# Sparse attention inside a hybrid decoder trunk: sign-flipped logits, reciprocals spread by two products, the mask's last operation on ScalarE, and the first pair's filling products moved to its first steps

**Profile.** One profiled execution on the slowest core, in us unless ns is written; L12 is line 12 of the kernel. 1 busy time (PEld: TensorE's weight loads), 2 busy tenths in 40 slices (PEclk: granted clock), 3 DMA queues, 4 the chain that ended last, 5 costly groups with the idle time before them and its releaser, 6 DMA issues.

```text
span 1067.4 us, 14745 instructions
## 1 busy us (share of the span) xinstructions
PE 985.2 (92%) x5706; PEld 800.3 (75%) x5706; DVE 679.1 (64%) x1190; ACT 458.8 (43%) x780; POOL 272.2 (25%) x199
## 2 busy tenths in 40 slices
PE   4997789989999899689999877999999999999997
PEld 3885669968877677467777565888888888888885
DVE  5313769997969688973555462467358575789252
ACT  6323552244433324334454564344337272766121
POOL 1310203201233322313132285121232131306200
PEclk8998999989999999989999998999999999999999
DMA  8251101200132223101010244222221111012152
GB/s 252 63 72 44 41 1 41 60 20 21 39 90 80 80 89 119 41 25 31 25 53 18 100 168 142 113 81 98 75 64 51 48 42 58 20 39 99 60 197 80
DMA packets 71740, 75.83 MB, mean 71 GB/s; under 512 B 5065, under 2 KB 58361, under 8 KB 71673
## 3 DMA queue, kind: packets, MB, share of 16 engines
q1 hardware_dynamic: 70400, 73.30, 21.9%
q10 hardware_dynamic: 1272, 1.62, 1.3%
HBM read 58.13 MB, written 16.25 MB: 70 GB/s over the span
## 4 chain that ended last, share of the span: by engine, by line
PE 81%; DVE 8%; ACT 5%; issue 3%; POOL 1%; DMA 1%; ACTq 0%; DVEq 0%; SPq 0%; POOLq 0%
PE ps L1586 23%; PE ps L1588 22%; PE ps L1587 22%; PE ps L1833 3%; PE ps L1817 2%; PE ps L1674 2%; DVE prob L1369 1%; PE ps L1676 1%; PE ps L1675 1%; ACT relu L862 1%; PE ps L1769 1%; DVE rank L1332 1%; DVE rank L1331 1%; DMA small<-in_gate_b 1%; POOL score L693 1%
## 5 line engine op out<-in xcount | busy, mean ns | idle before, releaser
L1586 PE MATMUL ps<-hH,wH 128*128 128x512 f32 x384 | 158.1, 412 | 16.7 <-DVE qkL L1357 11.6
L1230 DVE TENSOR_SCALAR_CACHE_REDUCE junk<-score,cand 128x384 bf16<-128x384 f32 (+2 forms) x192 | 169.6, 942 | 1.2
L1588 PE MATMUL ps<-hH,wL 128*128 128x512 f32 x384 | 151.8, 395 | 0.0
L1587 PE MATMUL ps<-hL,wH 128*128 128x512 f32 x384 | 151.4, 394 | 0.0
L613 POOL TENSOR_TENSOR wL<-raw,wH 128x1024 fp32r<-128x1024 f32 x32 | 77.2, 2417 | 155.6 <-ACT wH L769 155.6
L1586 PEld LDWEIGHTS ps<-hH,wH 128*128 128x128 f32 x384 | 73.2, 191 | 36.2 <-issue 22.3
L1586 PE MATMUL ps<-h1H,w_slot_H 128*128 128x512 f32 x256 | 99.8, 390 | 0.0
L1588 PE MATMUL ps<-h1H,w_slot_L 128*128 128x512 f32 x256 | 99.6, 389 | 0.0
L1587 PE MATMUL ps<-h1L,w_slot_H 128*128 128x512 f32 x256 | 99.6, 389 | 0.0
L1588 PEld LDWEIGHTS ps<-hH,wL 128*128 128x128 f32 x384 | 73.0, 190 | 16.0
L1587 PEld LDWEIGHTS ps<-hL,wH 128*128 128x128 f32 x384 | 73.4, 191 | 13.0
(11 more groups left out here) (242 smaller groups left out, 2197.2 us busy)
## 6 DMA issues: line engine op xcount, KB each, us to landing
raw<-in_even_w_in SPq DMA_DIRECT2D x32, 512.0 KB, 4.0
xt<-in_x SPq DMA_DIRECT2D x16, 512.0 KB, 5.6
raw<-in_odd_w_in SPq DMA_DIRECT2D x16, 512.0 KB, 3.9
gate_d<-gst SPq DMA_DIRECT2D x16, 256.0 KB, 2.3
raw_row<-in_even_w_out SPq DMA_DIRECT2D x8, 512.0 KB, 3.5
x_d<-xt SPq DMA_DIRECT2D x8, 512.0 KB, 2.6
raw_row<-in_odd_w_out SPq DMA_DIRECT2D x8, 512.0 KB, 3.3
xt<-x_d SPq DMA_DIRECT2D x8, 512.0 KB, 5.0
```

The source lines that it names most:

```text
L1230: return steps(dve.tensor_scalar(junk1[:, j % 3, 0:(qb + 1) * P], score_of(qb), threshold, None, op, ALU.add, accum_out=dst[:, j:j + 1]))
L1586: pe.matmul(dst, lH, rH, start=k == 0, stop=False)
L1587: pe.matmul(dst, lH, rL, start=False, stop=False)
L1588: return pe.matmul(dst, lL, rH, start=False, stop=k == nk - 1)
```

**Timings so far.**

- time of the kernel, median of 3 runs: 1071.03 us (1069.59 to 1071.83)
- the profiled execution's own time: 1069.15 us, span 1067.4 us
- TensorE busy: 985.2 us, 92% of the span
- VectorE, ScalarE, GpSimd busy: 679.1, 458.8, 272.2 us
- chain that ended last: PE 81%, DVE 8%, ACT 5%, issue 3%
- TensorE busy from 440 to 450 us, from 450 to 460 us: 6.88 and 6.27 of 10 us (VectorE 8.92 and 8.93)
- TensorE busy from 470 to 480 us: 5.94 of 10 us, mean granted clock 0.66 of full speed
- TensorE busy from 480 to 500 us, from 500 to 560 us: 20.00 of 20 us, 59.74 of 60 us
- TensorE busy from 620 to 660 us: 29.97 of 40 us

**Computes.**

```
q, k, v: 1024 tokens, 8 heads of 64; query blocks of 128 tokens
score[t, s] = sum_h w[t, h] * relu(q_idx[t, h] . k_idx[s])      # causal
idx    = the 256 keys with the largest score of each query
logits = q . k / sqrt(64) + bias(t - s)          # bias by distance, per head
logits = -inf where a key is not among idx or is later than t
p      = softmax(logits)
a_out  = (p @ v) * silu(gate)
```

**Patch.** The logits, the bias and the mask change sign, so that `masked` takes a minimum and the exponential uses scale -1 with this minimum as its bias; the negation of the maximum on VectorE (line 1375) is gone. The reciprocals are no longer copied over 64 columns on VectorE and transposed: two matmuls read them broadcast against the identity. The last operation of a mask (line 1334) becomes an activation on ScalarE, `finish_mask`, at the end of ScalarE's step; the next mask waits for it before it overwrites `rank`. On GpSimd the `low` of a weight column waits, in the steps that make masks, until that step's mask is ranked. The filling products are handed out as 5, 5, 4 and then 2 a step, in place of 4, 4, 2, 2, 2, 2, 4, 4 and then 2; three of these products go to PSUM banks 3 and 5 in place of bank 0, and each waits for the product that lay in the same bank before it.

```diff
 GROUPS = ([2, 5, 7], [3, 4, 6])
 COL = {qb: n for n, qb in enumerate(GROUPS[0] + GROUPS[1])}
 BITS = 31
-LOGIT_SCALE = (A_DIM ** -0.5, 1.0)
+LOGIT_SCALE = (-A_DIM ** -0.5, 1.0)
 
 
 def pieces(w):
...
 
     def PAIR_BANK(p, f):
 
-        return 7 if (p, f) == (0, 1) else 0
+        return {(0, 1): 7, (0, 2): 3, (0, 3): 5, (1, 0): 3}.get((p, f), 0)
+
+    def before_in_bank(p, f):
+
+        order = [(0, 0)] * (f > 0 or p > 0) + [divmod(i, 4) for i in range(2, 4 * p + f)]
+        return [key for key in order if PAIR_BANK(*key) == PAIR_BANK(p, f)][-1:]
 
 
     def keys(qb):
...
 
     parts = [(p, f, part) for p in range(PAIRS) for f in range(4) for part in range(4)][8:]
     FILLERS, ended = [], {}
-    for a, count in enumerate([4, 4, 2, 2, 2, 2, 4, 4] + [2] * 16):
+    for a, count in enumerate([5, 5, 4] + [2] * 21):
         FILLERS.append(parts[:count])
         for p, f, part in parts[:count]:
             ended[p, f] = a
...
         pool.memset(ident[:, :], 0.0).then_inc(pool_step, 1)
         pool.memset(epst, EPS).then_inc(const_done, 1)
         pool.memset(onet, 1.0).then_inc(const_done, 1)
+        pool.memset(farthest, FAR).then_inc(const_done, 1)
         pool.wait_ge(pool_step, 1)
         pool.affine_select(out=ident[:, :], in_=ident[:, :], compare_op=ALU.not_equal, fill=1.0, base=0,
                            pattern=[[-1, P]], channel_multiplier=1).then_inc(const_done, 1)
...
                 pool.memset(low_mask[:, :], 0.0).then_inc(pool_step, 1)
                 pool.wait_ge(pool_step, 2)
                 for b in range(2):
-                    pool.affine_select(out=mask_of(b), in_=mask_of(b), compare_op=ALU.is_ge, fill=NEG, base=b * P,
+                    pool.affine_select(out=mask_of(b), in_=mask_of(b), compare_op=ALU.is_ge, fill=FAR, base=b * P,
                                        pattern=[[-1, (b + 1) * P]], channel_multiplier=1).then_inc(mask_low, 1)
 
         pool.wait_ge(mask_low, 2)
...
             for p in range(1, PAIRS):
                 for j in range(2):
                     if a == ended[p - 1, 2 + j] + 1:
+                        if a + 2 < NT:
+                            pool.wait_ge(rank_ready, QBS.index(a + 2) + 1)
                         low(C_PAIR + 2 * p + j)
             if 25 <= a < 33:
                 low(C_WOE + a - 25)
...
             high_first(q)
             if q == 3:
                 act.wait_ge(bias_sum, 1)
-                act.activation(brow[:, :], ps[0:A_HEADS, 7, 0:3 * P], ACT.Copy).then_inc(bias_row, 1)
+                act.activation(brow[:, :], ps[0:A_HEADS, 7, 0:3 * P], ACT.Copy, scale=-1.0).then_inc(bias_row, 1)
                 act.wait_ge(bias_row, 1)
                 act.dma_start(bias_d, brow[:, :].unsqueeze(1).to_broadcast([A_HEADS, P, 3 * P])).then_inc(bias_out, 16)
             if q == 6:
...
 
         def exponent(n, e):
             i, c, w = buffer_of(n, e), column_of(n, e), (n % NT + 1) * P
-            act.wait_ge(max_ready[e], n + 1)
-            act.activation(prob[:, i, 0:w], prob[:, i, 0:w], ACT.Exp, bias=nmx[:, c:c + 1],
+            act.wait_ge(s_masked[e], n + 1)
+            act.activation(prob[:, i, 0:w], prob[:, i, 0:w], ACT.Exp, bias=least[:, c:c + 1], scale=-1.0,
                            accum_out=lsum[:, c:c + 1]).then_inc(exp_done[e], 1)
+
+        def finish_mask(qb):
+            w = (qb + 1) * P
+            act.wait_ge(rank_ready, QBS.index(qb) + 1)
+            act.activation(mask_of(qb), rank[:, 0:w], ACT.Identity, bias=farthest, scale=-FAR).then_inc(mask_ready, 1)
 
         def copy_turned(g, e):
             m = BLOCKS[g][2]
...
                         copy_turned(g, e)
                 if a < NW:
                     exponent(a, i)
-
+            if a + 2 < NT:
+                finish_mask(a + 2)
             for p in range(1, PAIRS):
                 for j in range(2):
                     if a == ended[p - 1, 2 + j] + 1:
...
         def make_mask(qb):
             w, j = (qb + 1) * P, COL[qb]
             th = cand_f[:, j:j + 1]
+            if QBS.index(qb):
+                dve.wait_ge(mask_ready, QBS.index(qb))
             own(dve.tensor_scalar(eqt[:, 0:w], score_of(qb), th, None, ALU.is_equal))
             own(dve.tensor_tensor_scan(rank[:, 0:w], onet.to_broadcast([P, w]), eqt[:, 0:w], 0.0, ALU.mult, ALU.add))
             own(dve.scalar_tensor_tensor(rank[:, 0:w], rank[:, 0:w], need[:, j:j + 1], eqt[:, 0:w], ALU.is_le, ALU.mult))
-            own(dve.scalar_tensor_tensor(rank[:, 0:w], score_of(qb), th, rank[:, 0:w], ALU.is_gt, ALU.add))
-            dve.tensor_scalar(mask_of(qb), rank[:, 0:w], -1.0, -NEG, ALU.add, ALU.mult).then_inc(mask_ready, 1)
-            dve.wait_ge(mask_ready, QBS.index(qb) + 1)
+            dve.scalar_tensor_tensor(rank[:, 0:w], score_of(qb), th, rank[:, 0:w], ALU.is_gt, ALU.add).then_inc(rank_ready, 1)
 
         def odd_decay():
             dve.wait_ge(lam_1, 1)
...
             dve.tensor_tensor_reduce(out=prob[:, i, 0:w].rearrange("p (b w) -> p b w", b=banks),
                                      in0=ps[:, b:b + banks, 0:wb],
                                      in1=mask_of(qb).rearrange("p (b w) -> p b w", b=banks),
-                                     scale=1.0, scalar=NEG, op0=ALU.add, op1=ALU.max,
-                                     accum_out=mx[:, c:c + 1]).then_inc(s_masked[e], 1)
-            dve.wait_ge(s_masked[e], n + 1)
-            dve.tensor_scalar(nmx[:, c:c + 1], mx[:, c:c + 1], -1.0, None, ALU.mult).then_inc(max_ready[e], 1)
+                                     scale=1.0, scalar=FAR, op0=ALU.add, op1=ALU.min,
+                                     accum_out=least[:, c:c + 1]).then_inc(s_masked[e], 1)
 
         def inverses(n):
             c = column_of(n, 0)
             for e in range(2):
                 dve.wait_ge(exp_done[e], n + 1)
-            own(dve.reciprocal(inv, lsum[:, c:c + 2]))
-            dve.tensor_copy(rl[:, n % 2, :, :], inv.unsqueeze(2).to_broadcast([P, 2, A_DIM])).then_inc(rl_ready, 1)
+            dve.reciprocal(inv, lsum[:, c:c + 2]).then_inc(rl_ready, 1)
 
         def attended(n):
             p, qb = divmod(n, NT)
-            dve.wait_ge(rl_full, n + 1)
+            dve.wait_ge(rl_full, 2 * (n + 1))
             dve.wait_ge(pv_done, 2 * (blocks_of[n][-1] + 1))
             toks = slice(qb * P, (qb + 1) * P)
             if p:
...
                 pe.wait_ge(w_lo, C_PAIR + 2 * p + j + 1)
                 if (p, f) == (0, 0):
                     pe.wait_ge(proj_copied, copy_count("g", C_PAIR - 1, 1))
-                elif (p, f) == (0, 1):
+                if (p, f) == (0, 1):
                     pe.wait_ge(st_ready, NCH - 2)
-                else:
-                    pe.wait_ge(proj_free, low_count("pair", p, f) - 1)
+                for key in before_in_bank(p, f):
+                    pe.wait_ge(proj_free, low_count("pair", *key))
             last = weights_first(PAIR_BANK(p, f), (wH[:, j], wL[:, j]), hf, ks=range(2 * part, 2 * part + 2))
             if part == 3:
                 last.then_inc(proj_full, 1)
...
             toks = slice(qb * P, (qb + 1) * P)
             h, l = qkH[p % 2], qkL[p % 2]
             pe.wait_ge(proj_free, low_count("pair", p, 1 if qb < NT // 2 else 3))
+            if n == NT // 2:
+                pe.wait_ge(proj_free, low_count("pair", 1, 0))
             if n:
                 for e in range(2):
                     pe.wait_ge(s_masked[e], n)
...
             pe.wait_ge(rl_ready, n + 1)
             if n:
                 pe.wait_ge(out_done, n)
-            pe.transpose(ps[:, 7, P:2 * P], rl[:, n % 2, :, :], ident[:, :]).then_inc(rl_full, 1)
+            both = [pe.matmul(ps[e * A_DIM:(e + 1) * A_DIM, 7, P:2 * P], inv[:, e:e + 1].to_broadcast([P, A_DIM]), ident[:, :],
+                              start=True, stop=True) for e in range(2)]
+            for ins in both:
+                ins.then_inc(rl_full, 1)
 
         def weigh(g):
             n, first, m = BLOCKS[g]
```

More of the change, by code:

```diff
@@ L41 @@
 NEG = -3.0e38
+FAR = 3.0e38
 AQ, AK, AV, AG = 0, 512, 1024, 1536
@@ L189, in build @@
     rl_wide = at("rl_wide", [P, P], F32, R1 + 62 * KB + 512)
-    rl = at("rl", [P, 2, 2, A_DIM], F32, R1 + 63 * KB)
     a_gate_0 = at("a_gate_0", [P, T], F32, R1 + 8 * KB)
@@ L230, in build @@
     ssq, rms, rstd = small[:, 2:10], small[:, 10:18], small[:, 18:26]
-    mx, nmx, lsum, inv = small[:, 176:180], small[:, 180:184], small[:, 30:34], small[:, 172:174]
+    least, lsum, inv = small[:, 176:180], small[:, 30:34], small[:, 172:174]
+    farthest = small[:, 184:185]
     b2 = small[:, 34:36]
@@ L337, in build @@
     near_ready = sem("near_ready")
-    s_full, s_masked, max_ready, exp_done = ([sem(f"{n}{e}") for e in range(2)] for n in ("s_full", "s_masked", "max_ready", "exp_done"))
+    s_full, s_masked, exp_done = ([sem(f"{n}{e}") for e in range(2)] for n in ("s_full", "s_masked", "exp_done"))
+    rank_ready = sem("rank_ready")
```

(4 more changed lines are left out.)

**Forecast.** VectorE's chain of masks was taken to bound the kernel from about 427 to 473 us, TensorE from 480 us on. 17.6 us lost against 14.0 gained made it 3.6 us slower: 1074.6 us, range 1068.5 to 1082.

**After the run.** New time over old: 1.0078, so slower.

The changed kernel takes 1078.38 us, median of 6 runs (1076.54 to 1082.82), against 1070.66 us of the kernel before beside it (1068.67 to 1071.83). The ratio is 1.0078 with a 95% interval of 1.0062 to 1.0094: 7.7 us slower. The forecast was 3.6 us slower: the direction is right and the size is about half of what came.

What follows compares the result with a forecast made beforehand.

Steps and rivals of the forecast that it cites:

- the moved products are won: Steps 6 and 7: four parts of six matmuls at 0.23 us move into the first steps, gaining 5.6 us.
- no low beside a mask: Mask steps: GpSimd's low no longer runs beside a mask; two masks shorten by 3.9 us in all.
- steps 3 to 5: VectorE loses the mask's last operation, a negation and a copy, 1.0 us each: 3 us gained.
- the 17.6 us lost in the sum: All forecast costs together, among them 13.1 us for late masked logits and 2 us for TensorE's low clock.
- the low clock: TensorE, standing still for over 5 us twice, may restart at the low clock: 2 us lost.
- The chain from ranked mask to masked logits: Steps 1 and 2: becomes 8.2 us from 1.95 and 1.4 us, losing 6.3 and 6.8, 13.1 us.
- the last steps: The latency-bound last steps of the kernel may give 1.5 us of gain.
- The way to the other side: Weights arrive while VectorE has other work, each wait costs half, moved products and shorter chain win: 1067 us; faster 0.18.

**Why the prediction was right in direction and too small.**

**The main cause.** The kernel became 7.7 us slower because the second pair's first products were moved to steps 1 and 2, while ScalarE makes the high part of their weights only after it has finished the step's mask. In both kernels the weights are split in steps 1 and 2; before, the products needed them one step later, now they need them in the same step. The order of the lists ties weights to masks: ranked mask, finish (0.72 us), high part (1.04 us), low part on GpSimd (2.34 us), two parts of a product, the next logits, and only then VectorE's next masked logits. This path was forecast as it came. TensorE waits 10.7 us in two places for the low weights. With the high part put ahead of the finish, and GpSimd's wait for the mask removed, the time was 1065.03 us; with GpSimd's wait removed alone it was 1076.94 us. So ScalarE's order is a gate, worth 11.9 us once GpSimd's wait is gone. GpSimd's wait would be a second one: with the high part put ahead and this wait kept, low could start at the ranked mask, 433.88 us in place of 435.73 us, and at 450.89 us in place of 452.83 us, so that by these rows some 6.9 of the 10.7 us would be left (an estimate; no run has this order). The products left where they were gave 1068.86 us with all the rest of the change, and the moved products alone, in the kernel before, gave 1067.78 us: neither part costs by itself.

**Right: the moved products are won.** Four parts of six matmuls, taken out of steps 6 and 7, were forecast to save 5.6 us. VectorE's rows of the kernel before, the split behind the last mask and the results of steps 8, 23 and 31:

```profile
473.24 0.68 DVE L1357 SCALAR_TENSOR_TENSOR qkL<-ps,qkH 128x512 fp32r<-128x512 f32 x1
...
507.24 0.29 DVE L1394 TENSOR_TENSOR mixT<-ps,rl_wide 128x128 f32<-128x128 f32 x1
...
606.09 0.29 DVE L1394 TENSOR_TENSOR mixT<-ps,rl_wide 128x128 f32<-128x128 f32 x1
...
653.82 0.29 DVE L1394 TENSOR_TENSOR mixT<-ps,rl_wide 128x128 f32<-128x128 f32 x1
```

and those of the changed kernel:

```profile
489.42 0.69 DVE L1374 SCALAR_TENSOR_TENSOR qkL<-ps,qkH 128x512 fp32r<-128x512 f32 x1 [1.17 <-ACT qkH L979]
...
517.57 0.29 DVE L1408 TENSOR_TENSOR mixT<-ps,rl_wide 128x128 f32<-128x128 f32 x1
...
618.48 0.29 DVE L1408 TENSOR_TENSOR mixT<-ps,rl_wide 128x128 f32<-128x128 f32 x1
...
664.52 0.29 DVE L1408 TENSOR_TENSOR mixT<-ps,rl_wide 128x128 f32<-128x128 f32 x1
```

The split comes 16.2 us late, the first result of the second pair (step 8) 10.3 us late: 5.9 us are regained between them. The moved products alone shorten this stretch from 34.0 to 27.8 us; with the products left in their old steps and all else changed it is 34.5 us.

**Right: no low beside a mask.** Forecast 3.9 us. From the first operation of a mask to its ranking the two masks went from 5.5 and 6.0 us to 3.7 and 4.2 us, 3.5 us in sum. Two rows of the kernel before:

```profile
429.50 2.39 POOL L613 TENSOR_TENSOR wL<-raw,wH 128x1024 fp32r<-128x1024 f32 x1 [1.34 <-ACT wH L769]
...
429.74 2.70 DVE L1332 SCALAR_TENSOR_TENSOR rank<-rank,need,eqt 128x512 f32<-128x512 f32 x1
```

VectorE's operation took 2.70 us here and 0.75 us without low beside it (line 1351 of the changed kernel, at 432.34 us). It ended 0.55 us after the low operation on GpSimd (432.44 against 431.89 us).

**Nearly right: steps 3 to 5.** Three microseconds were to be gained there by shorter work of VectorE, and 2.5 us lost again to splits that stand behind the finished mask and to a later first logit. These 2.5 us are part of the 17.6 us lost in the sum, and no run shows them. In the profiled executions the stretch from the masked logits of step 3 to the split after the last mask shrank from 28.5 to 27.5 us, 1.0 us. In step 4 the split wait ate the gain whole (2.10 us from ranking to masked logits before, 2.17 us after), in step 5, which has no split, 1.05 us came through (1.57 to 0.52 us). The first logits did come 2.3 us later in the profiled execution, but no run shows the change to be the cause: with the products left in their old steps they came just as late, with the moved products alone 0.4 us earlier than before.

**Wrong in size: the low clock.** The step that failed is the term for TensorE's restart after the two long waits, put at 2 us in all, the author's estimate. The kernel before shows such restarts: behind waits of 4.00 and 4.77 us for a split (ended at 453.73 and 474.06 us, line 1586) the granted clock was 0.52 from 454 to 456 us and 0.50 from 474 to 476 us, and 512-column matmuls started 0.43 us apart (475.05 to 475.48 us). The chain from ranked mask to masked logits was forecast at 8.2 us each time, without the clock, and measured 10.8 and 11.1 us. The difference is in the main the clock: after 4.45 and 6.2 us of standing still the twelve matmuls ran at a granted clock of 0.50 from the first to the last, 5.4 us for 2.8 us. That is 2.6 us at each place, 5.2 us in place of 2. It counts in full because the next logits, and with them VectorE and ScalarE, stand behind these matmuls. From start to start it is 0.43 us for these 512-column matmuls (439.14 to 439.57 us).

**Right: the last steps.** For them 1.5 us of gain were forecast, and from the result of step 23 to that of step 31, 47.7 us became 46.0 us, 1.7 us. (The prediction called TensorE busy throughout from 480 us on; from 620 to 660 us it was busy for 29.97 of 40 us.)

**Left out: the spread by products.** In the steps between, 8 to 23, the two products that spread the reciprocals stood in the sum at nothing, and they are not free. Two products run as four matmul instructions where one transpose ran as one. TensorE's timeline of the changed kernel, in a middle step:

```profile
532.89 0.40 PE L1602 MATMUL ps<-hH,wL 128*128 128x512 f32 x1
533.22 0.44 PE L1841 MATMUL ps<-ident,small 128*64 128x128 f32 x4
533.49 1.04 PE L1852 MATMUL ps<-pT,v 128*64 128x128 f32 x16
```

and that of the kernel before, in a like step:

```profile
521.54 0.40 PE L1588 MATMUL ps<-hH,wL 128*128 128x512 f32 x1
521.78 0.27 PE L1825 MATMUL ps<-ident,rl 128*128 128x128 f32 x1
521.98 1.09 PE L1833 MATMUL ps<-pT,v 128*64 128x128 f32 x16
```

From the last filling matmul's start to the first weighing it is 0.60 us against 0.44 us. In the steps that TensorE bounds this adds up: from the result of step 8 to that of step 23 the kernel before took 98.85 us, the changed one 100.91 us. Other kernels agree: with the spread products it was 100.97 us (filling products left in their old steps) and 100.98 us (high part first), with the transpose 98.84 us (moved products alone). No run has the spread alone, and the changed sign goes with it in all of these, so that the 2.1 us belong to the products is read from the matmul rows. Together the steps from 8 on lost 0.4 us (2.1 less 1.7) where 1.5 us of gain stood in the sum.

**The sum as it came out.** Taking the profiled spans: 13.9 us lost from the first masked logits to the split after the last mask (54.55 to 68.43 us), 5.9 regained by the moved products, 0.4 lost from step 8 on: 8.4 us; with the 2.3 us ahead of the attention, 10.7 us. The medians say 7.7 us; the two profiled executions lie 3.0 us further apart than the medians. Against the forecast of 3.6 us, the clock cost 3.2 us more than was put down for it and the spread products 2.1 us that were not put down; the other terms came out 0.5 us better in sum. Two small slips in the forecast's working change little: 24 matmuls at 0.23 us are 5.5 us, not 5.6, and the terms of the chain add up to 8.3 us, not 8.2.

**The way to the other side.** It was that the weights would arrive while VectorE had other work, for 1067 us. They did not; where their high part was put ahead of the mask's finish and GpSimd's wait taken out, each wait for them fell to 2.2 us or less and the kernel took 1065.03 us.

**What to carry to other kernels.**

When work is moved earlier, follow what it needs, weights and their splits, through every engine's own list, and look for an entry there that waits for the chain one wants to shorten: two changes that each gain can together put one engine's work behind another's. Look up in the trace the clock granted behind a gap on TensorE, and price the matmuls there with it, where what waits for them is the critical chain: here the clock was 0.50 behind two gaps of 4.45 and 6.2 us, and the 24 matmuls behind them took 5.2 us more. An operation taken off an engine that has idle time and given to the one that bounds the middle steps has to be priced there, step by step.

**What the runs showed of the hardware that was not expected.**

Two matmuls of 64 broadcast columns against a 128-column float32 operand run as four matmul instructions, where one 128x128 transpose of the same data ran as one; the steps with them were about 0.14 us longer (2.1 us over 15 steps). The mask's ranking, slowed by GpSimd's low to 2.69 us in the operation that took 0.75 us without it, costs less than keeping the two apart did here, where that made the weights late: 1065.03 us with them side by side, 1076.94 us with low behind the mask.
